# Preparations of three attentions moved under the input projection, and the second-table rows of the experts two heads behind the first-table rows

## The chip, the core and the metric

The kernel runs on one core of one Trainium2 chip. The metric is the device time of one execution in microseconds. The kernel before took 5281.24 us (median of 3 runs, 5279.34 to 5282.66).

## What is computed

A first block with two layers (feed-forward, three attentions with a gated merge, feed-forward) and a second block (mLSTM, gated delta rule, and a layer of product-key experts), for 512 tokens of width 1024 in float32. Of the first block, the change touches the input projection and what stands between it and two of the attentions:

```python
h = rms_norm(x, mix_norm[l])
(sb_q, sb_k, sb_v, mla_cq, mla_ckv, mla_kr, nsa_q, ck, cv, sk, sv, wk, wv,
 nsa_gate, merge_gate) = jnp.split(h @ w_in[l], offsets, axis=-1)
# mla
q = (rms_norm(c_q, q_norm) @ w_uq).reshape(B, S, MLA_HEADS, MLA_NOPE + MLA_ROPE)
kv = (rms_norm(c_kv, kv_norm) @ w_ukv).reshape(B, S, MLA_HEADS, MLA_NOPE + MLA_V)
q = rms_norm(q, gain_q)        # then rope of its last 32 columns; k the same
# nsa
q = rope(rms_norm(q_in.reshape(B, S, NSA_HEADS, hd), q_gain), pos)
k_cmp = rope(rms_norm(compress(cmp_k_in, cmp_pos_k, cmp_wk1, cmp_wk2), k_gain), ends)
p_cmp = masked_softmax(s_cmp, ends[None, :] <= pos[:, None])
```

The experts take, for each token and each of 8 heads, the 16 best of 16384 experts. Each of the 128 picks of a token is a row of 1024 numbers of a first table (`peer_u`, called u here) and one of a second (`peer_v`, v): the token's dot product with the u row, through a gelu, times the pick's softmax share among the head's 16 is the weight with which the v row is added to the token's output.

## The kernel before, in words

512 tokens are four blocks of 128 (`TB`), with a token on each partition. The code is written by hand for each engine; within a stage the engines wait on semaphores, and between stages all wait for each other (`core.next_stage()`).

**Input projection** (`in_projection`). First 8 steps with the columns of the stick-breaking attention's q and k. Then 6 steps of 372 columns each, token by row (`by_token`, L111): ScalarE (ACT) rounds the loaded weights to a high part (L639), VectorE (DVE) makes the low part (L678), TensorE (PE) multiplies in three products, and ACT and DVE copy two token blocks each out of PSUM, scaled (L644, L683). Two weight slots and two sets of four PSUM banks alternate, so that step n+2 may begin only when step n is copied out and its own weights are split.

**`mla_prepare`** is a stage of its own: squares of the compressed columns (ACT L761, L763), their roots, the scaling (DVE L853, L854), 12 transposes (PE L801), the copies with a gain (ACT L771), then for each block the two up-projections (PE L813, L816), copies out (ACT L787, L788), the head norms of q and k, the gain and the rotary turn (DVE L864 to L876, L838 to L842 for q; the same for k on GpSimd (POOL) L887, L888, L838 to L842), and the transposes by head (PE L831), which ACT copies (L778).

**`nsa_prepare`** is the same for the second attention: head norms (ACT L1194 to L1196, DVE L1272), for each block gain and turn (DVE L1299 to L1302, POOL L1335 to L1342) and transposes (PE L1247, L1252). Beside them the compressed keys and values: POOL copies the columns twice (L1325), PE transposes them (L1226), DVE adds positions (L1287), 64 matmuls give the hidden layer (PE L1233), and a short chain makes the key of 31 windows (DVE L1305 to L1316). **`compressed_attention`** follows in a further stage: 64 score matmuls (PE L1375), a softmax over all heads at once (DVE L1413 to L1429, ACT L1392), and 32 transposes (PE L1385), copied by ACT (L1397).

**`experts`** is the last stage. POOL issues one indirect DMA for each pick (`fetch`, L3258), which gathers a row of 4 KB for each of 128 tokens: 0.524 MB. There are 512 for u and 512 for v. Each table has a ring of 8 slots in SBUF; a fetch waits until its slot has been used. A pass p over eight rounds (heads) fetches the u rows of block p and, between them, the v rows of block p-1: so v lies one token block (8 heads) behind u, the first pass has u alone, and a fifth pass v alone. The indices of each round are copied to a fixed place first (`stage`, L3251). DVE takes the dot product with each u row (L3455) and between these picks the top 16 of the heads to come (L3390 to L3412). When a block's 128 dot products are there, ACT makes one exp and one gelu of all (L3358, L3363) and DVE the weights (`weigh`). ACT turns each weight into a 128x128 diagonal (L3338), PE multiplies it with the v row (L3306); in the last pass DVE adds two of each eight rows by itself (L3472).

## Time and profile before

| | |
|---|---|
| median of 3 runs | 5281.24 us (5279.34 to 5282.66) |
| the profiled execution, its own time | 5284.51 us |
| its span (first to last instruction) | 5282.7 us |
| mean granted TensorE clock | 0.923 |
| PE / DVE / ACT / POOL busy | 83% / 52% / 26% / 23% |
| input projection to attention, layer 1: `mla_prepare` | 544.0 to 617.7 us |
| `nsa_prepare`, `compressed_attention`, layer 1 | 672.9 to 727.7, 727.7 to 751.6 us |
| experts, from first to last fetch | 3764.3 to 5264.1 us |

Times are microseconds from the first instruction. A row of a timeline has the start, the duration, the engine, the line of the kernel, the operation, output<-input with the shapes, and how many were merged into the row; in brackets how long the engine was idle before it and what ended that. A row of windows has, for a stretch, the busy time and number of instructions of each engine, the granted TensorE clock as a share of 2.4 GHz, the mean busy share of the 16 DMA engines, and what they moved.

### The profile page before, as it was taken

Reading aid. Unit: us, or ns where it says so; the run is one execution under the profiler, and the core shown is the slowest. Engines: PE = TensorE matmul, PEld = TensorE weight load, DVE = VectorE, ACT = ScalarE, POOL = GpSimd, SP = SyncE. Lnnn points to the kernel's source line nnn. Section 1 sums busy time; section 2 is a strip of 40 time slices with the busy share of each in tenths; the row PEclk is TensorE's granted clock in tenths of the full one; section 3 lists DMA queues with packets and bytes.
Section 4 is the critical chain, followed back from the end, with each engine's and each line's share of the span. In section 5 each row is a group of like instructions: output and inputs, shape, how many; then the busy total and the mean of one; then the engine's idle time right before and its main releaser. Section 6 shows DMA issues by size and latency. Waiting matters only on the chain. (4 is left out here: it accounts for less than half of the span.)

```text
span 5282.7 us, 55615 instructions
## 1 busy us (share of the span) xinstructions
PE 4380.7 (83%) x19168; PEld 3120.8 (59%) x19168; DVE 2764.3 (52%) x4809; ACT 1377.7 (26%) x2479; POOL 1204.7 (23%) x1281
## 2 busy tenths in 40 slices
PE   7999768999999997699999997888406777677788
PEld 6889545878878886557788784786402222222233
DVE  4433558444344334585444336665796566565532
ACT  3222335232232222363322212323101111111121
POOL 0000212000000002120000000001356666666665
PEclk9999769999999998689999998889759999999999
DMA  3222001222322220003222220002599999999998
GB/s 117 95 82 92 11 18 43 95 86 95 103 88 95 96 79 34 18 7 107 90 92 100 80 96 5 1 1 92 198 324 364 365 354 370 353 372 370 362 351 316
DMA packets 199899, 794.84 MB, mean 150 GB/s; under 512 B 23728, under 2 KB 24240, under 8 KB 186544
## 3 DMA queue, kind: packets, MB, share of 16 engines
q0 software_dynamic: 147456, 536.94, 26.9%
q1 hardware_dynamic: 52272, 255.77, 13.8%
q8 instruction: 90, 1.47, 0.1%
q14 instruction: 81, 0.66, 0.0%
HBM read 790.52 MB, written 2.10 MB: 150 GB/s over the span
## 5 line engine op out<-in xcount | busy, mean ns | idle before, releaser
L3306 PE MATMUL bank<-arena 128*128 128x512 f32 x1920 | 960.9, 632 | 324.4 <-DMA arena<-peer_v,arena 261.2
L109 PE MATMUL bank<-arena_rounded,weights_rounded 128*128 128x512 f32 (+1 forms) x3072 | 1202.7, 392 | 17.1 <-DVE weights_rounded L1633 6.5
L111 PE MATMUL bank<-arena_rounded,weights_rounded 128*128 128x512 f32 (+1 forms) x3072 | 1198.6, 390 | 0.0
L3306 PEld LDWEIGHTS bank<-arena 128*128 128x128 f32 x1920 | 340.2, 194 | 941.6 <-DMA arena<-peer_v,arena 595.3
L110 PE MATMUL bank<-h_t_rounded,weights_rounded 128*128 128x512 f32 x1872 | 729.9, 390 | 0.0
L109 PEld LDWEIGHTS bank<-arena_rounded,weights_rounded 128*128 128x128 f32 x3072 | 577.7, 188 | 144.0 <-issue 9.4
L111 PEld LDWEIGHTS bank<-arena_rounded,weights_rounded 128*128 128x128 f32 x3072 | 577.5, 188 | 124.4
L3258 POOL DMA_INDIRECT arena<-peer_v,arena x512 | 483.5, 944 | 308.3 <-issue 162.0
L3258 POOL DMA_INDIRECT weights<-peer_u,arena x512 | 485.8, 949 | 206.0 <-issue 157.4
L110 PE MATMUL bank<-arena_rounded,weights_rounded 128*128 128x512 f32 (+1 forms) x1200 | 469.4, 391 | 0.0
L3338 ACT ACTIVATE arena<-const_sb,arena 128x128 f32<-128x128 f32 x480 | 174.2, 396 | 1068.0 <-issue 405.3
L887 POOL TENSOR_TENSOR arena<-arena,small 128x768 f32<-128x768 f32 x8 | 18.0, 2246 | 1766.4 <-DVE small L873 1766.4
L110 PEld LDWEIGHTS bank<-h_t_rounded,weights_rounded 128*128 128x128 f32 x1872 | 352.0, 188 | 74.4
L3455 DVE CUSTOM_DVE_ANT_0 weights<-weights,bank 128x1024 f32<-128x1024 f32 x256 | 311.1, 1215 | 130.5 <-DMA weights<-peer_u,arena 105.8
L3455 DVE CUSTOM_DVE_ANT_0 arena<-weights,bank 128x1024 f32<-128x1024 f32 x256 | 310.9, 1214 | 115.4 <-DMA weights<-peer_u,arena 94.9
L461 DVE TENSOR_TENSOR scratch<-bank,tail 128x512 f32<-128x512 f32 x88 | 60.8, 691 | 398.7 <-PE bank L111 398.7
L474 DVE TENSOR_TENSOR weights_rounded<-weights,weights_rounded 128x1024 fp32r<-128x1024 f32 x88 | 107.1, 1225 | 292.9 <-ACT weights_rounded L424 292.9
L110 PEld LDWEIGHTS bank<-arena_rounded,weights_rounded 128*128 128x128 f32 x1200 | 225.7, 188 | 46.9
L412 ACT CAST weights_rounded<-weights 128x2048 fp32r<-128x2048 f32 x80 | 152.9, 1911 | 297.9 <-PE bank L111 297.9
L2382 POOL TENSOR_TENSOR weights<-scratch 128x2048 f32<-128x2048 f32 x1 | 3.6, 3599 | 939.1 <-POOLq L2137 939.1
L455 DVE TENSOR_TENSOR weights_rounded<-weights,weights_rounded 128x2048 fp32r<-128x2048 f32 x80 | 183.3, 2292 | 31.4 <-ACT weights_rounded L412 31.4
L3294 PE MATMUL bank<-const_sb,h_t 128*128 128x128 f32 x32 | 6.2, 366 | 209.5 <-DVEq L3513 205.9
(490 smaller groups left out, 6146.2 us busy)
## 6 DMA issues: line engine op xcount, KB each, us to landing
weights<-ffn_wi SPq DMA_DIRECT2D x80, 1024.0 KB, 4.8
weights<-ffn_wo SPq DMA_DIRECT2D x88, 512.0 KB, 3.3
weights<-merge_w SPq DMA_DIRECT2D x48, 768.0 KB, 4.2
weights<-w_in_tok SPq DMA_DIRECT2D x12, 1488.0 KB, 6.6
weights<-w_in_fm SPq DMA_DIRECT2D x30, 512.0 KB, 3.2
arena<-ffn_wi SPq DMA_DIRECT2D x8, 1024.0 KB, 8.2
arena<-w_in_qk SPq DMA_DIRECT2D x16, 512.0 KB, 3.5
weights<-w_out SPq DMA_DIRECT2D x16, 512.0 KB, 4.4
```

Source lines behind the costliest of these rows:

```text
L109: nc.tensor.matmul(out, left[0], right[0], start=start, stop=False)
L110: nc.tensor.matmul(out, left[0], right[1], start=False, stop=False)
L111: return nc.tensor.matmul(out, left[1], right[0], start=False, stop=stop)
L412: nc.scalar.copy(flat(up_hi[i]), up_raw[i]).then_inc(up_hi_ready[i], 1)
L455: nc.vector.tensor_tensor(flat(up_lo[i]), up_raw[i], flat(up_hi[i]), ALU.subtract).then_inc(up_ready[i], 1)
L461: nc.vector.tensor_tensor(scaled_b, m.bank[:, 2 * i + 1, :], m.rate_row, ALU.mult).then_inc(b_scaled[i], 1)
L474: nc.vector.tensor_tensor(down_lo[i], down_raw[i], down_hi[i], ALU.subtract).then_inc(down_ready[i], 1)
L887: link(nc.gpsimd.tensor_tensor(k, k, per_head(key_scales[t % 2], QK_MLA), ALU.mult))
L3258: nc.gpsimd.indirect_dma_start(to[n], None, table, bass.IndirectOffsetOnAxis(ap=index[:, i * N + n:i * N + n + 1], axis=0))\
L3306: last = nc.tensor.matmul(m.bank[:, PE_BANK[t % 2] + b, :], diagonal[:, n, :], row_v[n][:, b * SEQ:(b + 1) * SEQ], start=False, stop=stop)
L3338: nc.scalar.activation(diagonal[:, n, :], m.ident, ACT.Copy, scale=weight).then_inc(diagonal_ready[n], 1)
L3455: v.tensor_tensor_reduce(out=junks[n % 2], in0=row_u[n], in1=wide(H_BANK[t % 2]), scale=1.0, scalar=0.0, op0=ALU.mult, op1=ALU.add, accum_ ...
```

## The change

It has two independent parts.

**The first block.** The token-major columns of the projection come in another order, so that the compressed columns of the first attention and the queries and keys of the second come out first; the six steps are written out instead of looped. Behind step 1 (counted from 0) ACT and DVE normalise the compressed columns, behind step 2 DVE scales and turns the queries of two blocks, behind 3 and 4 one block each, and POOL turns the keys. The loads of gains and up-projection weights move into this stage too. `mla_prepare` begins with its 12 transposes. ACT now squares q and k and folds the head gains into its copies (`copy_heads`) and into the rotary tables, so DVE has two reductions, the scaling and three turning operations for each block. `nsa_prepare` and `compressed_attention` are one stage: the compressed columns are turned by 32 matmuls straight from the projection's output, queries and keys are only transposed and copied, and the transposes of p are copied by ACT and DVE in turn over five banks. The 2 MB of `cmp_w1` load during the first attention.

On DVE, one block of the head norms in `mla_prepare` was before:

```order
L864 COPY arena<-arena 128x8x64
L865 COPY arena<-arena 128x8x32
L866 TENSOR_TENSOR scratch<-arena 128x768
L867 TENSOR_REDUCE small<-scratch 128x8
L868 TENSOR_TENSOR scratch<-arena 128x768
L869 TENSOR_REDUCE small<-scratch 128x8
...
L875 TENSOR_TENSOR arena<-arena,small 128x768
L876 TENSOR_TENSOR arena<-arena,small 128x768
L838 TENSOR_TENSOR arena<-arena,const_sb 128x256
L839 TENSOR_TENSOR arena<-arena,const_sb 128x256
L842 TENSOR_TENSOR arena<-arena 128x8x32
```

and is now (line numbers of the changed kernel):

```order
L979 TENSOR_REDUCE small<-arena 128x8
L980 TENSOR_REDUCE small<-arena 128x8
L981 TENSOR_SCALAR small<-small 128x8
L982 TENSOR_SCALAR small<-small 128x16
L984 RECIPROCAL small<-small 128x16
L987 COPY small<-small 128x8
L988 TENSOR_SCALAR small<-small 128x8
L989 TENSOR_TENSOR weights<-weights,small 128x768
L991 TENSOR_TENSOR arena<-weights 128x256
L992 TENSOR_TENSOR arena<-weights 128x256
L994 TENSOR_TENSOR weights<-arena 128x8x32
```

Two copies, two squarings and the gain's multiplication are gone from DVE.

**The experts.** All loops are written out; the fetch reads its index straight from `m.index`. A step is now a head (32 of them, `STEPS`), and the v rows of head s-2 (`LAG`) are fetched between the u rows of head s. So u alone is fetched for the first two heads and v alone for the last two. Exp, gelu and weights are made for each head: `open_head(s-1)` on ACT between the two halves of the diagonals of head s-2, and `weigh(s-1)` on DVE behind the 13th row of head s. Only the last two heads have rows that DVE adds. On ACT, in the steady part of the experts, every head now has, where before a whole block of 128 diagonals had one exp and one gelu:

```order
L3386 ACTIVATE arena<-const_sb,arena 128x128 x16
L3392 ACT_TABLE_LOAD
L3392 ACTIVATE arena<-arena 128x16
L3395 ACT_TABLE_LOAD
L3395 ACTIVATE arena<-arena,tail 128x16
```

On POOL, the first rounds and the first v row were before, with `stage` in each round and u alone up to the end of the first pass:

```order
L3251 COPY arena<-arena 128x16
L3258 DMA weights<-peer_u,arena 128x1024 x16
L3251 COPY arena<-arena 128x16
L3258 DMA weights<-peer_u,arena 128x1024 x16
```

and are now u alone for two heads (32 fetches and the first of the third) and then a v row behind each u row:

```order
L3326 DMA weights<-peer_u,arena 128x1024 x33
L3326 DMA arena<-peer_v,arena 128x1024
L3326 DMA weights<-peer_u,arena 128x1024
L3326 DMA arena<-peer_v,arena 128x1024
```

The core of the diff:

```diff
-TOK_SIZES = dict(sb_v=HW, cq=Q_LORA, ckv=KV_LORA, kr=ROPE, nq=HW, ck=KV_W, cv=KV_W, sk=KV_W, sv=KV_W, wk=KV_W,
-                 wv=KV_W, gate=BRANCHES * HEADS)
+TOK_SIZES = dict(cq=Q_LORA, ckv=KV_LORA, kr=ROPE, nq=HW, sk=KV_W, wk=KV_W, ck=KV_W, cv=KV_W, sb_v=HW, sv=KV_W, wv=KV_W,
+                 gate=BRANCHES * HEADS)
...
-            with act.Fori(0, tok_rounds - 1) as r:
-                for i in range(SLOTS):
-                    tok_copy(r, i)
-                    split_tok(r + 1, i)
-            for i in range(SLOTS):
-                tok_copy(tok_rounds - 1, i)
+            for step in range(TOK_STEPS):
+                tok_copy(step)
+                if step + SLOTS < TOK_STEPS:
+                    split_tok(step + SLOTS)
+                if step == 1:
+                    latent_squares()
+                elif step == 2:
+                    query_squares()
+                elif step == 3:
+                    window_squares()
...
+            def queries(t):
+                q = tok(m, "nq")[:, t, :].rearrange("p (h c) -> p h c", h=HEADS)
+                link(nc.vector.tensor_tensor(q, q, per_head(sums[:, t, 0:HEADS], HD), ALU.mult))
...
+                link(nc.vector.tensor_tensor(q, turn_q[:, 0], turn_q[:, 1], ALU.add))
...
+                if step + SLOTS < TOK_STEPS:
+                    split_tok(step + SLOTS)
+                if step == 1:
+                    latents()
+                elif step == 2:
+                    query_scales()
+                    dve.wait_ge(tables_ready, 1)
+                    queries(0)
+                    queries(1)
+                elif step == 3:
+                    window_scales()
+                    queries(2)
+                elif step == 4:
+                    queries(3)
...
+            for i, name in enumerate(("sk", "wk")):
+                pool.wait_ge(scales_ready, i + 1)
+                x = tok(m, name).rearrange("p t (g c) -> p t g c", g=GROUPS)
...
+                link(nc.gpsimd.tensor_tensor(x, x, scale, ALU.mult))
...
+                q, k = by_head(q_tok[t % 2]), by_head(k_tok[t % 2])
+                nc.scalar.copy(q.rearrange("p (b h) c -> p b h c", b=2), m.bank[:, 0:2, 0:384].rearrange("p b (h c) -> p b h c", h=4))
+                nc.scalar.copy(k[:, :, 0:HD], kv_of(0))
+                nc.scalar.copy(m.mla_v[:, t, :].rearrange("p (h c) -> p h c", h=HEADS), kv_of(1)).then_inc(up_copied, 1)
+                act.wait_ge(up_copied, t + 1)
+                nc.scalar.activation(squares[t % 2][:, 0:NQ], q_tok[t % 2], ACT.Square)
+                nc.scalar.activation(by_head(squares[t % 2][:, NQ:]), k[:, :, 0:HD], ACT.Square).then_inc(squared, 1)
...
-                link(nc.vector.tensor_tensor(sq, k_tok[t % 2], k_tok[t % 2], ALU.mult))
-                link(nc.vector.tensor_reduce(head_sums[:, 8:16], sq.rearrange("p (h c) -> p h c", h=HEADS), AX.X, ALU.add))
-                link(nc.vector.tensor_tensor(sq, q_tok[t % 2], q_tok[t % 2], ALU.mult))
-                link(nc.vector.tensor_reduce(head_sums[:, 0:8], sq.rearrange("p (h c) -> p h c", h=HEADS), AX.X, ALU.add))
...
                 link(nc.vector.tensor_tensor(q, q, per_head(head_sums[:, 0:8], QK_MLA), ALU.mult))
-                link(nc.vector.tensor_tensor(q, q, spread(head_gain[:, 0:QK_MLA], HEADS), ALU.mult))
-                rotate(nc.vector, link, q, t, turn[:, 0:2]).then_inc(q_ready, 1)
+                x = q[:, :, HD:QK_MLA]
...
-            pool.wait_ge(loaded, 32)
             for t in range(TB):
...
-                link(nc.gpsimd.tensor_tensor(k, k, per_head(key_scales[t % 2], QK_MLA), ALU.mult))
-                link(nc.gpsimd.tensor_tensor(k, k, spread(head_gain[:, QK_MLA:], HEADS), ALU.mult))
-                rotate(nc.gpsimd, link, k, t, turn[:, 2:4]).then_inc(k_ready, 1)
-                pool.wait_ge(k_ready, t + 1)
...
-                        last = nc.tensor.transpose(m.bank[:, 4 + 2 * i + g, t * P:(t + 1) * P], cmp_twice[i][:, t, g], m.ident[:])
+                        for odd in range(2):
+                            last = nc.tensor.matmul(m.bank[pair_half(odd), 4 + 2 * i + g, t * HD:(t + 1) * HD],
+                                                    tok(m, name)[:, t, g * HD:(g + 1) * HD], m.ident[:, odd::2], start=True, stop=True)
...
+            for t in range(3):
+                turn_queries(t)
             for kv in range(2):
-                to = m.bank[:, 3, kv * GROUPS * N_CMP:(kv + 1) * GROUPS * N_CMP]
+                pe.wait_ge(windows_ready, 4 * kv + 4)
...
+            turn_queries(3)
+            for t in range(3):
+                turn_keys(t)
             pe.wait_ge(hidden_ready, 1)
...
-            for i, name in enumerate(("ck", "cv")):
-                src = tok(m, name).rearrange("p t (g c) -> p t g c", g=GROUPS)
-                for j in range(2):
-                    last = nc.gpsimd.tensor_copy(cmp_twice[i][:, :, :, j * HD:(j + 1) * HD], src)
-                last.then_inc(cmp_copied, 1)
...
+            for i in range(1, 2 * TB, 2):
+                dve.wait_ge(turned, i + 1)
+                nc.vector.tensor_copy(*copy_place(i)).then_inc(p_copied_dve, 1)
...
+        mla_prepare(core, m)
...
-        nsa_prepare(core, m, at(a["cmp_w1"], l), at(a["nsa_small"], l), None)
-        core.next_stage()
-        compressed_attention(core, m)
+        nsa_prepare(core, m)
...
+    STEPS = TB * PH
+    LAG, AHEAD, PIECES = 2, LATE, 2
...
-            def stage(to, sem, t, r, i):
-                nc.gpsimd.tensor_copy(to[i], m.index[:, t, bass.ds(r * RING, RING)]).then_inc(sem, 1)
-                pool.wait_ge(sem, r + (t * ROUNDS + 1))
...
+                pool.wait_ge(used[n], use(step, i))
                 pool.sem_inc(granted, 1)
...
+                nc.gpsimd.indirect_dma_start(to[n], None, table, bass.IndirectOffsetOnAxis(ap=m.index[:, step // PH, at_:at_ + 1], axis=0))\
                     .then_inc(loaded[n], 16)
-            def round_(p, r, even):
-                if p < TB:
-                    stage(stage_u, staged_u, p, r, even)
...
                 for i in range(2):
                     for n in range(N):
-                        if p < TB:
-                            fetch(a["peer_u_2"], row_u, stage_u[even], used_u, loaded_u, p, r, i, n)
-                        if p >= 1:
-                            fetch(a["peer_v_2"], row_v, stage_v[even], used_v, loaded_v, p - 1, r, i, n)
...
-                    with pool.Fori(0, ROUNDS // 2) as g:
...
-                    for n in MULTIPLIED if t == TB - 1 else range(N):
-                        act.wait_ge(used_v[n], use(t, r, i))
-                        weight = acts[t % 2][:, bass.ds(r * RING + i * N + n, 1)]
-                        nc.scalar.activation(diagonal[:, n, :], m.ident, ACT.Copy, scale=weight).then_inc(diagonal_ready[n], 1)
+            def diagonals(step, i):
...
+                for n in multiplied(step):
+                    act.wait_ge(used_v[n], use(step, i))
+                    nc.scalar.activation(diagonal[:, n, :], m.ident, ACT.Copy, scale=place(step, i, n)).then_inc(diagonal_ready[n], 1)
+            def open_head(step):
+                if step >= PH - LATE:
+                    act.wait_ge(index_ready, step - (PH - LATE) + 1)
+                nc.scalar.activation(picked(step), picked(step), ACT.Exp).then_inc(exp_done, 1)
+                act.wait_ge(dotted, step + 1)
+                t = step // PH
+                nc.scalar.activation(head(acts, step), head(acts, step), ACT.Gelu, scale=m.rate_tok[:, t:t + 1]).then_inc(gelu_done, 1)
...
+            for s in range(1, STEPS + LAG):
+                if s >= LAG:
+                    act.wait_ge(weighted, s - LAG + 1)
+                    diagonals(s - LAG, 0)
+                if s <= STEPS:
+                    open_head(s - 1)
+                if s >= LAG:
...
                         for _ in range(PIECES):
                             next(meanwhile, None)
+                        if i == 1 and n == N // 2 and step >= 1:
+                            weigh(step - 1)
...
+            def weigh(step):
+                gate_sum = m.choose[:, 1728 + step % PH:1729 + step % PH]
+                dve.wait_ge(exp_done, step + 1)
+                link(v.tensor_reduce(gate_sum, picked(step), AX.X, ALU.add))
+                link(v.reciprocal(gate_sum, gate_sum))
+                dve.wait_ge(gelu_done, step + 1)
```

## Rows read from the trace of the kernel before

**Rows 1.** One of the costliest groups of the page (busy, mean ns | idle before).

```profile
L3258 POOL DMA_INDIRECT arena<-peer_v,arena x512 | 483.5, 944 | 308.3 <-issue 162.0
```

**Rows 2.** Windows, layer 1: projection, `mla_prepare`, `nsa_prepare`, `compressed_attention`.

```profile
470.00:500.00 30.00, 30.00 (x180) 30.00 (x179) 8.75 (x6) 5.53 (x6) 0.00 (x0) 1.00 0.28 102
...
544.00:617.70 73.70, 37.96 (x124) 25.20 (x125) 50.69 (x71) 22.50 (x56) 28.00 (x20) 0.70 0.06 19
...
672.90:727.70 54.80, 26.75 (x122) 24.28 (x122) 31.41 (x46) 15.39 (x30) 25.62 (x32) 0.54 0.11 42
727.70:751.60 23.90, 13.09 (x96) 11.89 (x97) 8.25 (x12) 6.71 (x10) 0.00 (x0) 0.54 0.00 1
```

**Rows 3.** Timeline of DVE in the projection's token-major steps.

```profile
502.79 3.26 DVE L678 TENSOR_TENSOR weights_rounded<-weights,weights_rounded 128x2976 fp32r<-128x2976 f32 x1 [7.61 <-ACT weights_rounded L639]
...
519.29 3.26 DVE L678 TENSOR_TENSOR weights_rounded<-weights,weights_rounded 128x2976 fp32r<-128x2976 f32 x1 [7.88 <-ACT weights_rounded L639]
526.40 1.12 DVE L683 TENSOR_SCALAR arena<-bank,tail 128x372 f32<-128x372 f32 x2 [3.85 <-PE bank L111]
```

**Rows 4.** Timeline of PE at the start of `mla_prepare`.

```profile
549.83 2.82 PE L801 MATMUL bank<-const_sb,arena 128*128 128x128 f32 x12 [7.22 <-DVE arena L854]
553.52 5.19 PE L813 MATMUL bank<-weights,arena 128*128 128x384 f32 x8 [0.87 <-ACT arena L771]
558.55 1.88 PE L816 MATMUL bank<-weights,arena 128*128 128x512 f32 x4
```

**Rows 5.** Timeline of DVE in `mla_prepare`: parts of the first block, start of the second.

```profile
562.41 0.43 DVE L864 COPY arena<-arena 128x512 f32<-128x512 f32 x1 [12.64 <-ACT arena L788]
...
564.07 0.95 DVE L867 TENSOR_REDUCE small<-scratch 128x8 f32<-128x768 f32 x1
...
569.05 2.11 DVE L876 TENSOR_TENSOR arena<-arena,small 128x768 f32<-128x768 f32 x1
571.19 1.91 DVE L838 TENSOR_TENSOR arena<-arena,const_sb 128x256 f32<-128x256 f32 x1
573.13 0.83 DVE L839 TENSOR_TENSOR arena<-arena,const_sb 128x256 f32<-128x256 f32 x1
...
574.86 0.83 DVE L864 COPY arena<-arena 128x512 f32<-128x512 f32 x1
```

**Rows 6.** Timeline of PE in `nsa_prepare` and `compressed_attention`.

```profile
686.55 13.88 PE L1233 MATMUL bank<-arena,weights 128*128 128x62 f32 x64 [8.76 <-DVE arena L1287]
...
701.79 1.12 PE L1247 MATMUL bank<-const_sb,arena 128*128 128x128 f32 x4
...
744.57 6.05 PE L1385 MATMUL bank<-const_sb,arena 128*31 128x128 f32 x32 [9.74 <-DVE arena L1429]
```

**Rows 7.** Timeline of all engines, same two stages.

```profile
680.19 1.28 ACT L1199 ACT_TABLE_LOAD   x1
...
681.29 5.12 DVE L1287 TENSOR_TENSOR arena<-bank,nsa_small_sb 64x496 f32<-64x496 f32 x8
...
720.68 0.28 DVE L1305 COPY arena<-bank 31x128 f32<-31x128 f32 x1
...
727.78 7.04 PE L1375 MATMUL bank<-cmp_kv,weights 64*128 64x31 f32 x64 [0.54 <-PEq L1182]
```

**Rows 8.** Windows, experts: first fetches; u alone; u and v; v alone.

```profile
3764.00:3846.00 82.00, 1.99 (x10) 1.59 (x8) 64.63 (x107) 0.11 (x1) 56.28 (x62) 0.50 0.97 371
...
3764.30:3962.60 198.30, 1.69 (x8) 1.29 (x7) 176.00 (x399) 1.59 (x2) 123.30 (x138) 0.50 0.92 338
3962.60:5071.50 1108.90, 793.55 (x1590) 277.69 (x1591) 664.88 (x1680) 151.91 (x404) 736.13 (x813) 0.96 0.95 363
5071.50:5264.10 192.60, 173.89 (x400) 71.63 (x399) 45.99 (x43) 39.80 (x101) 122.86 (x137) 1.00 0.95 355
```

**Rows 9.** Timeline of POOL in the experts, behind one of its stalls.

```profile
4069.72 0.94 POOL L3258 DMA_INDIRECT arena<-peer_v,arena  x1 [3.98 <-DMA weights<-w_in_tok]
```

**Rows 10.** Timeline of ACT in the experts.

```profile
4069.04 2.15 ACT L3338 ACTIVATE arena<-const_sb,arena 128x128 f32<-128x128 f32 x7 [9.40 <-DMA weights<-w_in_tok]
```

More of the change, by code:

```diff
@@ new lines, in query_squares @@
+            def query_squares():
+                columns_in(act, 2)
+                for t in range(TB):
+                    if t >= 2:
+                        act.wait_ge(summed, t - 1)
+                    nc.scalar.activation(squares[t % 2], tok(m, "nq")[:, t, :], ACT.Square).then_inc(squared, 1)
+                act.wait_ge(summed, TB - 1)
+                nc.scalar.activation(squares[0].rearrange("p (t c) -> p t c", t=TB), tok(m, "sk"), ACT.Square).then_inc(squared, 1)
+                act.wait_ge(mean_ready, 1)
+                nc.scalar.activation(of_qs, of_qs, ACT.Sqrt).then_inc(rooted, 1)
@@ L1235, in _ @@
             last.then_inc(hidden_done, 1)
+            turn_queries(3)
+            for t in range(3):
+                turn_keys(t)
             pe.wait_ge(hidden_ready, 1)
-            for kv in range(2):
+            for kv, (to, done) in enumerate((((KC, 128), kc_done), ((VC, 0), vc_done))):
+                if kv == 1:
+                    pe.wait_ge(q_copied, 3)
                 for g in range(GROUPS):
-                    last = nc.tensor.matmul(m.bank[0:N_CMP, 4, (kv * 2 + g) * HD:(kv * 2 + g + 1) * HD],
-                                            hidden[:, 2 * kv + g, :], w2[:, kv, :], start=True, stop=True)
@@ new lines, in _ @@
+            pe.wait_ge(k_copied, 1)
+            pe.wait_ge(kc_copied, 1)
+            for b in range(TB):
+                for h in range(HEADS):
+                    at_ = (b * HH + h // 2) * N_CMP
+                    last = nc.tensor.matmul(m.bank[:, SCORE + h % 2, at_:at_ + N_CMP], m.nsa_q[pair_half(h), h // 2, b * P:(b + 1) * P],
+                                            m.k_cmp[pair_half(h), h // HH, :], start=True, stop=True)
+            last.then_inc(score_done, 1)
+            pe.wait_ge(scaled, 1)
@@ new lines, in _ @@
+            pe.wait_ge(k_copied, TB)
+            pe.wait_ge(vc_copied, 1)
+            for b in range(TB):
+                for e in range(2):
+                    i = 2 * b + e
+                    if i >= len(P_BANKS):
+                        before = i - len(P_BANKS)
+                        pe.wait_ge(p_copied_dve if before % 2 else p_copied_act, before // 2 + 1)
+                    for j in range(HH):
+                        at_ = (b * HH + j) * N_CMP
+                        last = nc.tensor.transpose(m.bank[0:N_CMP, P_BANKS[i % len(P_BANKS)], j * P:(j + 1) * P],
+                                                   scores[:, e, at_:at_ + N_CMP], m.ident[:])
+                    last.then_inc(turned, 1)
@@ L1845, in rows, with column @@
         return np.broadcast_to(v[:, None, :], (L, P, v.shape[-1]))
+    def column(n):
+        out = np.ones((L, P, 1), np.float32)
+        out[:, :HD, 0] = f(n)[:, :HD]
+        return out
     w_in = f("w_in")
     n_tok = 2 * HW + TOK_W
+    ends = 2 * HW + np.cumsum([TOK_SIZES[n] for n in TOK_GIVEN])
+    given = {n: w_in[:, :, e - TOK_SIZES[n]:e] for n, e in zip(TOK_GIVEN, ends)}
     gates = w_in[:, :, n_tok:].reshape(L, DK, P, BRANCHES, DK, P).transpose(0, 4, 3, 2, 1, 5).reshape(L, DK, BRANCHES, P, -1)
@@ L3236, in wide, with use, multiplied, place @@
         return m.bank[:, b:b + 2, :].rearrange("p b c -> p (b c)")
[L3238 to L3244 removed]
+    def use(step, i):
+        return 2 * step + i + 1
+    def multiplied(step):
+        return MULTIPLIED if step >= STEPS - LAG else range(N)
+    def place(step, i, n):
+        return acts[step // PH % 2][:, step % PH * RING + i * N + n:step % PH * RING + i * N + n + 1]
+    def head(of, step):
+        return of[step // PH % 2][:, step % PH * RING:(step % PH + 1) * RING]
+    def picked(step):
+        return m.picked[:, step // PH, step % PH * RING:(step % PH + 1) * RING]
     with nc.Block() as block:
@@ L3248, in _, with fetch @@
         def _(pool):
-            def stage(to, sem, t, r, i):
-                nc.gpsimd.tensor_copy(to[i], m.index[:, t, bass.ds(r * RING, RING)]).then_inc(sem, 1)
-                pool.wait_ge(sem, r + (t * ROUNDS + 1))
-            def fetch(table, to, index, used, loaded, t, r, i, n):
-                pool.wait_ge(used[n], use(t, r, i))
+            def fetch(table, to, used, loaded, step, i, n):
+                at_ = step % PH * RING + i * N + n
+                pool.wait_ge(used[n], use(step, i))
```

813 lines of the change are left out of this document (377 added, 436 removed).

## Prediction

> **What bounds the kernel now.** I read the page's costliest groups first, then windows over the stages that the change touches, then the timelines inside them, because the share of busy time says nothing of a stage with its own limit. Three things are to be seen.
>
> The token-major steps of the projection are PE's: in [rows 2] PE is busy 30.00 of 30 us at full granted clock, DVE 8.75, ACT 5.53, POOL 0. So there is room for other engines' work. How tight the hand-overs are is in [rows 3]: the last weight split begins at 519.29, ends at 522.55, and DVE then idles 3.85 us until PE finishes the step. Anything that makes a split over 3.85 us late stops PE.
>
> Behind it, `mla_prepare` (73.7 us), `nsa_prepare` (54.8) and `compressed_attention` (23.9) are chains through several engines, with PE busy only about half of the time [rows 2]: in the first PE starts after 7.22 us of idle time [rows 4], and then DVE's chain sets a pace of 12.45 us for each of four blocks [rows 5]. The second layer has the same stages with the same lengths. So what leaves these chains is saved whole, twice.
>
> The experts are held by the transfers: the DMA engines are busy 0.92 to 0.95 of every phase and no other engine is busy throughout [rows 8]. A fetch occupies POOL only 0.944 us [rows 1]. The rates per fetch of 0.524 MB are: u alone 198.3 us for 128, 1.549 us each; but the first 64, with no choosing on DVE beside them, in 82 us, 1.28 each; u and v together 1108.9 us for 768, 1.444 each; v alone 192.6 for 128, 1.505 each. In the paired phase POOL stalls 29 times for over 2.5 us, 116 us together, as in [rows 9].
>
> **The change, part by part.**
>
> *Projection.* Behind step 2 DVE gets 5 reductions and two blocks of 4 operations. Priced by the reduction of 0.95 in [rows 5] and about 1 us for each operation of 512 columns, with 2 us for small ones and waits on ACT: 4.8 + 8 + 2 = 15 us. It starts behind the split that ends at 506.05 [rows 3], so it ends near 521; then come a copy (1.1) and the split (3.26), done near 525.4, against 526.40, when PE needs it. It just fits: **0**. If each of the 8 operations took 2.11 us, as the slowest in [rows 5], it would end 8.9 us later, and PE would wait 8 us; that is the upper end. Nothing is gained here, since PE does the same matmuls. ACT's squares and POOL's turning of keys lie in idle time of the same steps; their cover ends with the sixth step, where nothing of them is left. SP's extra loads (1.3 MB) stand in its queue ahead of the weights for step 2; it loads one of 1.5 MB per step of 16 us, so they are hidden too.
>
> *`mla_prepare`*, from its start. Transposes 2.82, two copies done near 3; the up-projections were 5.19 + 1.88 [rows 4] behind an idle PE with the clock low in this stage (0.70 in [rows 2]); now PE comes straight from a full stage, so I take 4.7 for both: 7.7. ACT's three copies and two squarings, each of the size of the 0.43 us copy in [rows 5] up to twice it, 3.4: 11.1. A DVE block is then 2 reductions (1.90), the scaling (0.96, the shape of the reduction), three turning operations (1.91 + 0.83 + 0.83), and 5 small ones with a root on ACT between them, 2.5: 8.9. Four blocks 35.7, PE's last transposes, copies and the stage's end 4.4. Sum 51, against 73.7: **-23**. Ends: without contention (0.83 for 1.91) and with 1.5 us for the small ones, a block is 6.9 and the stage 42.7, -31; with the clock low, and a block of 11 because ACT's copies stand ahead of its roots, 62.6, -11.
>
> *`nsa_prepare` with `compressed_attention`*, 78.7 us before. 32 small matmuls at the pace of [rows 6] (13.88 / 64 = 0.217): 6.9. Half of the positions' addition, 5.12 / 2 [rows 7]: 2.6. Hidden layer 13.9. Then the last query turn and three key turns, which PE has ahead of the key matmuls, 1.1 + 3 x 1.4 from the 1.12 in [rows 6]: 5.3, and 0.5 for those matmuls. The window keys' chain and its transposes, 720.68 to 727.78 [rows 7]: 7.1. Scores 7.04, softmax 734.86 to 744.57: 9.7. Transposes 6.05 and the end 1.0: 7.1. Sum 60, against 78.7: **-19**. The per-block work of 4 x 6.6 us has gone under the projection; late next is PE's turning between hidden layer and keys. Ends: -24 (the turns fall into the 2.6 us wait) and -13 (the addition is waited for whole, the banks' copies lag).
>
> *Experts.* Fetches stay 1024 and bytes too. u alone 32 x 1.28 = 41, pairs 960 x 1.444 = 1386, v alone 32 x 1.505 = 48: 1475, against 1500: **-25**. The choosing on DVE, which slowed u alone to 1.549, now lies beside pairs, where DVE had 60% of its time in use [rows 8]. The 64 staging copies go from POOL, priced 0 since the transfers hold the pace. ACT gets two table loads of 1.28 [rows 7] and two small activations for each head, 3.3 us in a head of 32 x 1.444 = 46 us, where it was busy 14% [rows 8]. The new wait: ACT's diagonals of head s wait for `weigh(s)` behind row 13 of head s+1; the v rows that need them are fetched from the start of head s+2, so 3 to 4 rows, some 9 to 11 us, are in hand. ACT is seen to be late by 9.40 us before a burst of seven diagonals [rows 10]. That is just inside. I take 0 for it. Ends of the part: -45, if the rate of the pairs falls by 0.02 us, and +20.
>
> The weight of ACT's switches is where the Trainium skill speaks against this change. The row shows 1.28 us for a load [rows 7]. ScalarE: Activation LUTs, section What ACT_TABLE_LOAD costs, adds a drain of about 1.38 us to each switch. By it the two switches of a head would be 5.3 us instead of 2.6, still inside a head's idle time, but off the slack above.
>
> *Sum:* 2 x (-23) + 2 x (-19) - 25 = -109. The profiled execution took 5284.5 us, which gives 5175.5; it lies 3.3 above the median, so **5172 us**.
>
> **The rivals.**
>
> *Gates late (13%).* ACT's lateness [rows 10] and its 3.3 us come together, the diagonals miss their v rows, the v slots stay taken, and POOL, whose queue holds u and v in turn, holds back u as well. 1 to 2 us for each of 32 heads: +32 to +64, so near 5217. For it: ACT waits now on DVE in each head. Against: 9 to 11 us in hand.
>
> *The same, deciding (4%): slower than before.* If each head's weights come over 3.4 us too late, 32 heads cost over 109 us and eat the whole gain; at 5 us, 160 us, the time is 5332. It would need a lateness of 13 us on average in every head, and [rows 10] has one of 9.40 in a burst.
>
> *Preparations not hidden (9%).* The late split costs 8 us per layer, and the two chains give only 11 and 13: 2 x (8 - 11 - 13) - 25 = -57, so 5224.
>
> *The stalls go (7%).* The 29 in the paired phase hold 116 us of idle POOL [rows 9]. If they come of POOL's loops and the reading of indices through registers, straight code removes half or all: -58 to -116, so 5056 to 5114. For: POOL waits there although rows had been used long before. Against: the transfers stand still in them too, and stalls fall in the straight rounds of the first pass as well. The Trainium skill has the rule behind this rival: Runtime: NRT & Kernel Launch, section Instruction fetch mechanics, says that a taken branch out of the fetched window stops an engine until its code is there, and that kernels prefer unrolling for that. By that rule the time would be this rival's; the stalls in straight rounds speak against it here.
>
> *It does not do what it says (1%).* v two heads behind u needs weights of a head in time; the order of the rows is fixed by POOL's queue, so this can't fail except as a wait.
>
> **How the numbers follow.** The forecast has 66%; its own range is 5145 to 5200. The range 5130 to 5222 adds the sum of good ends that is likely to fall together (2 x -29, 2 x -24, -45: -151, 5130) and the milder part of the late gates and of the preparations not hidden; what is left out are the stalls gone, slower than before, and half of each tail, some 19%. About 0.2% (10.6 us) is what a measurement can tell from no change. Faster: all but the deciding rival and a little around it, 93%; same 3%; slower 4%.
>
> **What would show it.** Right: projection steps with PE still busy throughout and no idle time before the sixth; `mla_prepare` near 51 us with DVE's pace at 9; the joined stage near 60; in the experts 32 fetches of u, then pairs at 1.44 us, first to last fetch 1475 us. Wrong: PE waiting on L740's split; PE waiting on the diagonals of L3386 rather than on v rows; POOL waiting on PE for a v slot every head; or a paired rate other than 1.42 to 1.46, which would make the experts' term wrong by 10 us for each 0.01.

## The result and the profile after

The changed kernel takes 5127.99 us (median of 8 runs, 5123.89 to 5134.37), the kernel before beside it 5282.25 us (5279.34 to 5287.56): a ratio of 0.9709, 95% interval 0.9699 to 0.9720. That is 154 us less, where 109 were forecast, and 2 us below the lower end of the range of 5130 to 5222.

The profiled execution has a span of 5126.8 us. Where the time came from, by the first score matmul of an attention or the first fetch, in the two traces:

| us from the first instruction | before | after | gained so far |
|---|---|---|---|
| first attention starts, layer 1 | 617.71 | 591.14 | 26.6 |
| second attention starts, layer 1 | 751.62 | 690.88 | 60.7 |
| third attention starts, layer 1 | 845.48 | 784.77 | 60.7 |
| first attention starts, layer 2 | 2106.21 | 2016.10 | 90.1 |
| second attention starts, layer 2 | 2239.83 | 2113.78 | 126.1 |
| first fetch of the experts | 3764.31 | 3634.44 | 129.9 |
| last fetch | 5263.1 | 5105.5 | 157.6 |

So the first block gave some 126 us against 84 forecast, the experts 28 against 25. The 4 us between layer 2 and the first fetch lie in stages that the change does not touch: from the start of the second attention of layer 2 to the first fetch, the 14 traces of this document have 1518.6 to 1524.9 us, so 4 us is what such executions differ by. The 28 us are of two traces as well. From first to last fetch, the eight traces with v two heads behind u take 1471.0 to 1484.8 us (median 1478), the four with the experts of before 1498.8 to 1507.8 (median 1505).

The windows of the changed stages of layer 1 answer to [rows 2]: the projection, `mla_prepare`, and the joined stage (columns as there):

```profile
470.00:500.00 30.00, 30.00 (x179) 30.00 (x179) 11.18 (x17) 8.59 (x30) 1.85 (x4) 1.00 0.29 102
...
543.90:591.10 47.20, 32.56 (x124) 21.30 (x124) 23.39 (x44) 24.73 (x43) 9.32 (x8) 0.82 0.00 1
645.50:690.90 45.40, 29.66 (x292) 25.54 (x292) 21.32 (x39) 12.34 (x19) 0.00 (x0) 0.77 0.00 1
```

TensorE is still busy for 30.00 of 30 us under the added work. `mla_prepare` went from 73.7 to 47.2 us, and the joined stage takes 45.4 where its two parts took 78.7. The third column from the end is the granted clock: 0.77 in the joined stage, where it was 0.54 in both of its parts [rows 2].

TensorE's timeline in the joined stage shows what the clock means (L1323 transposes of the compressed columns, L1332 hidden layer, L1358 scores, L1372 transposes of p):

```profile
646.32 2.09 PE L1323 MATMUL bank<-const_sb,arena 128*64 128x64 f32 x64 [0.93 <-PEq L1037]
...
651.05 7.36 PE L1332 MATMUL bank<-arena,weights 128*128 128x62 f32 x64 [1.18 <-DVE arena L1428]
...
667.56 6.41 PE L1358 MATMUL bank<-cmp_kv,weights 64*128 64x31 f32 x64 [0.39 <-ACT cmp_kv L1395]
683.71 6.13 PE L1372 MATMUL bank<-const_sb,arena 128*31 128x128 f32 x32 [9.74 <-DVE arena L1469]
```

The same 64 matmuls of the hidden layer took 13.88 us in [rows 6] and take 7.36 here. Look at the brackets ahead of them: 8.76 us of idle TensorE there, 1.18 here. The windows of this stage give the clock at each place:

```profile
651.00:658.00 7.00, 6.95 (x62) 6.95 (x63) 2.52 (x4) 0.89 (x1) 0.00 (x0) 1.00 0.00 0
658.00:664.00 6.00, 6.00 (x54) 3.69 (x55) 2.79 (x6) 1.76 (x4) 0.00 (x0) 1.00 0.00 0
...
668.00:674.00 6.00, 5.97 (x60) 5.83 (x58) 0.00 (x0) 0.72 (x1) 0.00 (x0) 0.52 0.01 3
```

The granted clock is 1.00 (2.4 GHz) up to the window keys' chain, and near 0.50 (1.2 GHz) for most of the scores, after TensorE had been idle for 2.57 us in that chain.

A block of `mla_prepare` on DVE answers to [rows 5]:

```profile
553.74 0.95 DVE L979 TENSOR_REDUCE small<-arena 128x8 f32<-128x768 f32 x1 [10.11 <-ACT arena L966]
...
556.61 1.83 DVE L989 TENSOR_TENSOR weights<-weights,small 128x768 f32<-128x768 f32 x1
558.47 0.72 DVE L991 TENSOR_TENSOR arena<-weights 128x256 f32<-128x256 f32 x1
...
560.24 0.95 DVE L979 TENSOR_REDUCE small<-arena 128x8 f32<-128x768 f32 x1
...
572.51 0.95 DVE L979 TENSOR_REDUCE small<-arena 128x8 f32<-128x768 f32 x1 [5.90 <-ACT arena L966]
...
580.23 0.95 DVE L979 TENSOR_REDUCE small<-arena 128x8 f32<-128x768 f32 x1 [1.35 <-ACT arena L966]
```

A block takes 6.5 us, not the 8.9 of the sum: the first turning operation takes 0.72 where 1.91 was carried over from [rows 5]. But the blocks do not follow each other without a gap, as the sum had them: before the third, DVE waits 5.90 us for ACT's squares (L966), and ACT for TensorE's up-projections, before the fourth 1.35.

The experts, as in [rows 8] (u alone, pairs, v alone):

```profile
3634.40:3679.80 45.40, 4.44 (x26) 4.25 (x24) 33.58 (x55) 2.13 (x4) 31.15 (x34) 0.54 0.94 359
3679.80:5058.00 1378.20, 985.17 (x1972) 350.10 (x1972) 829.80 (x2107) 267.49 (x611) 905.46 (x958) 0.95 0.96 366
5058.00:5106.40 48.40, 42.50 (x93) 17.67 (x93) 12.32 (x16) 12.35 (x29) 30.95 (x33) 0.96 0.95 351
```

45.4 + 1378.2 + 48.4 = 1472 us, against 1475 forecast; a fetch in pairs takes 1378.2 / 960 = 1.436 us. The stalls of [rows 9] did not go with straight code: in the paired phase POOL is idle for over 2.5 us 44 times, 166 us together. That phase is longer than it was; the comparison at equal length is e8 below.

### The profile page after: what moved, and what is told of

The parts are those of the page before. It is cut to its first block and busy times, and to the rows that moved or that the text cites. A ratio compares the mean times of both kernels' runs of the same rounds, so it can differ in the third digit from the quotient of the medians.

```text
span 5126.8 us, 55048 instructions
## 1 busy us (share of the span) xinstructions
PE 4410.2 (86%) x19408; PEld 3110.4 (61%) x19408; DVE 2711.6 (53%) x4849; ACT 1467.2 (29%) x2612; POOL 1142.5 (22%) x1177
## 5 line engine op out<-in xcount | busy, mean ns | idle before, releaser
L3362 PE MATMUL bank<-arena 128*128 128x512 f32 x2016 | 1024.6, 638 | 408.9 <-DMA arena<-peer_v,arena 322.7
L3362 PEld LDWEIGHTS bank<-arena 128*128 128x128 f32 x2016 | 360.3, 196 | 1069.1 <-DMA arena<-peer_v,arena 667.7
L110 PEld LDWEIGHTS bank<-arena_rounded,weights_rounded 128*128 128x128 f32 x1200 | 226.0, 188 | 47.2
L424 ACT CAST weights_rounded<-weights 128x1024 fp32r<-128x1024 f32 x88 | 91.9, 1053 | 303.8 <-PE bank L111 303.8
```

Source lines behind the costliest of these rows:

```text
L110: nc.tensor.matmul(out, left[0], right[1], start=False, stop=False)
L424: nc.scalar.copy(down_hi[i], down_raw[i]).then_inc(down_hi_ready[i], 1)
L3362: last = nc.tensor.matmul(m.bank[:, PE_BANK[t % 2] + b, :], diagonal[:, n, :], row_v[n][:, b * SEQ:(b + 1) * SEQ], start=False, stop=stop)
```

## The experiments

Twelve kernels ran in three groups, each group on one chip beside the kernel before, which took 5296, 5293 and 5291 us there. Kernels are therefore compared by their ratio to before; 0.001 is 5.3 us. The changed kernel is at 0.9709. Where traces are compared, spans between two instructions are.

**Are there two parts that add? (e1, e2)** e1 is the kernel before with the changed function `experts`; e2 is the changed kernel with that function of before.

> The kernel before with the changed experts alone. The parts add: -28 us against before (1472 us from first to last fetch instead of 1500), so 5254. If the experts gain more than the two traces show because a shifted start changes their transfers, another figure, -20 or -45.

> The changed first block with the experts of before. The parts add: -126 to -130 us against before, so 5154. Together with e1 the two should give the -154 of the whole change within 3 us; a remainder over 5 us would mean that the parts act on each other.

Measured: e1 5265.48 us, ratio 0.9940 (0.9924 to 0.9957), -32 us. e2 5166.43, ratio 0.9754 (0.9733 to 0.9775), -130. Sum -162, against -154, with intervals of 9 and 11 us to either side: the parts add within what this can tell. The surplus over the forecast is in the first block.

**Is it the clock? (e3, e4, e5)** Two theories of the joined stage: it gained because TensorE came through it at 2.4 GHz, or because there are fewer hand-overs. e3 holds TensorE back ahead of the hidden layer in the changed kernel:

```diff
+            pe.wait_ge(idled, 12)
             for kv in range(2):
                 pe.wait_ge(windows_ready, 4 * kv + 4)
...
+            for n in range(12):
+                if n:
+                    pool.wait_ge(idled, n)
+                nc.gpsimd.tensor_copy(m.z[:, 5568:6592], m.scratch[:, 0:1024]).then_inc(idled, 1)
```

> The changed kernel, with TensorE held for about 9 us before the hidden layer of the joined stage, by 12 copies of GpSimd into a free place. Theory of the clock: the hidden layer takes 13.9 us instead of 7.4 and the turning behind it about 8 instead of 4.2, on top of the delay of 9: +17 to +20 us per layer, +34 to +40 against the changed kernel (5128), so about 5165. Theory of the structure: the delay alone, +9 per layer, 5146.

Measured: 5177.16 us, ratio 0.9775 (0.9759 to 0.9791): 35 us over the changed kernel (30 over its repetition e11). TensorE's timeline in e3:

```profile
645.65 1.53 PE L1309 MATMUL bank<-const_sb,arena 128*128 128x128 f32 x12
656.86 13.91 PE L1335 MATMUL bank<-arena,weights 128*128 128x62 f32 x64 [9.68 <-POOL arena L1482]
```

Between stage entry and hidden layer it lost 13.22 - 4.73 = 8.5 us by the wait itself; but the second attention starts 62.5 us after the first transposes (706.19 - 643.64, and the same in layer 2), where it was 44.6. So 9.5 us per layer are clock: 6.5 in the hidden layer (13.91 for 7.36), the rest nearly all in the turning behind it. The theory of structure, the delay alone, would have given 17 us for both layers, not 35.

The other way round, e4 and e5 keep TensorE busy in that wait of the kernel before:

```diff
             last.then_inc(cmp_turned, 1)
+            for n in range(34):
+                nc.tensor.transpose(m.bank[:, 0, n % 4 * P:(n % 4 + 1) * P], m.ident[:], m.ident[:])
             pe.wait_ge(w1_loaded, 16)
```

> The kernel before, with 34 useless transposes on TensorE in the wait of nsa_prepare between the transposes of the compressed columns and the hidden layer (their output is overwritten later). Theory of the clock (the joined stage gained 15 us more than forecast because TensorE came into it without a gap and kept 2.4 GHz): the 64 matmuls of the hidden layer take 7.4 us instead of 13.9, in both layers, so -10 to -13 us against before. Theory of the structure (the gain came of fewer hand-overs): 0, or a few us more where the filler runs past the end of the wait.

e4 measured 5288.48, ratio 0.9988 (0.9979 to 0.9998), and its trace says that the test had missed its condition:

```profile
673.60 3.99 PE L1229 MATMUL bank<-const_sb 128*128 128x128 f32 x34
682.59 13.88 PE L1235 MATMUL bank<-arena,weights 128*128 128x62 f32 x64 [5.00 <-DVE arena L1289]
```

The filler took 0.117 us each and left 5.00 us idle; the hidden layer is at 13.88 as before. It says nothing between the theories, though it shows a hidden layer at half clock behind 5.00 us of idle TensorE. e5 is the same with 76 in place of 34.

> The kernel before, with 76 useless transposes of TensorE instead of the 34 of e4, which had ended 5.00 us before the hidden layer and left it at 13.88 us. Now they last about 9 us, up to the hidden layer. Theory of the clock: the 64 matmuls take 7.4 us, so -10 to -13 us for the two layers, against before; the later waits of the stage (4 us each) let the clock fall again, so nothing more. Theory of the structure: 0.

Measured: 5273.62, ratio 0.9968 (0.9955 to 0.9980), -17 us. From the first to the second attention it took 127.4 and 126.9 us in the two layers, against 133.9 and 133.6 before: -13.2 by the trace. TensorE's timeline:

```profile
678.40 8.69 PE L1229 MATMUL bank<-const_sb 128*128 128x128 f32 x76
687.50 7.33 PE L1235 MATMUL bank<-arena,weights 128*128 128x62 f32 x64 [0.41 <-DVE arena L1289]
...
701.79 1.11 PE L1249 MATMUL bank<-const_sb,arena 128*128 128x128 f32 x4 [4.94 <-DVE arena L1304]
```

Nothing of the computation had changed, and the hidden layer takes 7.33 us. After the next wait of 4.94 us the transposes are at their slow 1.11 again, as in [rows 6]. For the hidden layer and the turning behind it the clock is shown, from both sides.

**Can more be had of it? (e6, e12)** e6 fills five waits of TensorE in each layer of the changed kernel, in banks that are free there:

```diff
-                    pe.wait_ge(ready, t + 1)
                     if t >= 1:
                         pe.wait_ge(heads_copied, 4 * (t - 1) + i + 1)
+                    if i == 0:
+                        keep_busy(4, (26, 0, 26, 36)[t])
+                    pe.wait_ge(ready, t + 1)
...
             turn_keys(3)
+            for n in range(16):
+                nc.tensor.transpose(m.bank[:, 1, n % 4 * P:(n % 4 + 1) * P], m.ident[:], m.ident[:])
             pe.wait_ge(kc_ready, 1)
...
             last.then_inc(score_done, 1)
+            for n in range(76):
+                nc.tensor.transpose(m.bank[:, 3, n % 4 * P:(n % 4 + 1) * P], m.ident[:], m.ident[:])
             pe.wait_ge(scaled, 1)
```

> The changed kernel, with useless transposes of TensorE in five of its waits in each layer: three in mla_prepare ahead of the transposes of q (26, 26, 36), in the joined stage ahead of the window keys (16) and under the softmax (76). Theory of the clock: the scores take 3.2 us instead of 6.4, and the two attentions behind, whose first 20 us run at half clock, start at full clock and gain about 8 us each: -15 to -20 us per layer, -30 to -40 against the changed kernel. If only gaps and not the clock mattered, 0 or slightly slower, by the filler that runs past a wait.

Measured: 5124.85, ratio 0.9686 (0.9669 to 0.9702), 12 us below the changed kernel's. The expectation of -30 to -40 is missed.

The first fetch, at 3626.6 instead of 3634.4, says little: in the seven traces that have this first block without filler it lies anywhere from 3627.4 to 3637.2. In layer 1 the same code takes 44.6 to 47.3 us from the first transposes of `mla_prepare` to the attention, and the first attention takes 52.0 to 55.2, with a granted clock in its second 10 us of 0.71 in e7 and 0.50 in the changed kernel. The joined stage, from its first transposes to the second attention, takes 44.6 in all of them. So the filler's gain is better read from the four stretches that it touches, from first transposes to attention. They add up to 178.3 to 181.0 us in the seven traces, and to 171.7 in e6: 7 to 9 us less.

What gained were the transposes of p, 3.66 us in both layers instead of 6.13 and 6.57, the head transposes of `mla_prepare`, and the scores of layer 2 alone. TensorE's timeline at the scores of layer 1 and of layer 2:

```profile
662.03 0.30 PE L1357 MATMUL bank<-const_sb,arena 31*128 31x31 f32 x2 [0.66 <-DVE arena L1456]
662.73 6.08 PE L1366 MATMUL bank<-cmp_kv,weights 64*128 64x31 f32 x64 [0.39 <-ACT cmp_kv L1405]
...
2082.59 0.30 PE L1357 MATMUL bank<-const_sb,arena 31*128 31x31 f32 x2 [0.66 <-DVE arena L1456]
2083.29 3.76 PE L1366 MATMUL bank<-cmp_kv,weights 64*128 64x31 f32 x64 [0.39 <-ACT cmp_kv L1405]
```

In layer 1 the clock fell before the scores in spite of the filler, in layer 2 it did not, with the same idle times ahead of them. The attentions still begin slowly: the windows of e6 at the start of the first attention are

```profile
591.00:600.00 9.00, 8.29 (x35) 5.90 (x36) 4.81 (x19) 4.40 (x23) 0.00 (x0) 0.56 0.50 208
600.00:610.00 10.00, 10.00 (x54) 6.43 (x53) 5.37 (x16) 4.23 (x16) 0.00 (x0) 0.71 0.01 2
```

with short gaps at the end of the stage before (2.23 us ahead of the last filler, 1.44 at the change of stage). So a busy TensorE in the stage before was not enough to have the next one start at full clock, and I can't say from these runs why the clock fell there. e12 has shorter fillers where e6 ran past the wait (62 and 24 for 76 and 36); e11 is the changed kernel again, beside it.

> The fillers of e6 shortened where they ran past the wait (62 instead of 76 under the softmax, 24 instead of 36 ahead of the last turn of q). e6 took 8 us off the experts' start by the trace; with 1 to 1.5 us less of overrun in each layer, -8 to -13 us against e11. If the shorter filler lets the clock fall before the attentions, -4 or less.

> The changed kernel itself, beside the others on the same chip: 0.971 of before.

Measured: e12 5121.73 us, ratio 0.9680 (0.9664 to 0.9696); e11 5136.28, ratio 0.9718 (0.9700 to 0.9737). The ratio of e12 is 0.0038 below that of e11, or 20 us, and their intervals don't overlap, though only 0.0004 lie between them. The four stretches take 167.8 us in e12, so 10 to 13 less than in the seven traces without filler, in line with the 8 to 13 expected. What the time shows beyond that isn't explained by the filler: the profiled execution of e12 is the slowest of its four (5131.27 us) and has the longest way from first to last fetch of the eight (1484.8), so it shows nothing of a gain there. e12 and e6 can't be told apart by their times (0.9680 and 0.9686). TensorE in e12, under the softmax:

```profile
666.77 9.61 PE L1370 MATMUL bank<-const_sb 128*128 128x128 f32 x62
676.59 3.68 PE L1382 MATMUL bank<-const_sb,arena 128*31 128x128 f32 x32 [0.20 <-DVE arena L1479]
```

**What makes the experts' gain? (e7, e8)** The distance of the v rows behind the u rows is the constant `LAG`, 2 heads in the change. e7 has 3, e8 has 8, the distance of before, with all else of the changed experts. Only the place of the transposes of h had to follow:

```diff
-    LAG, AHEAD, PIECES = 2, LATE, 2
+    LAG, AHEAD, PIECES = 8, LATE, 2
...
-                if step % PH == LAG and 1 <= step // PH < TB - 1:
-                    t = step // PH
+                if (step + LAG) % PH == 4 and 1 <= (step + LAG) // PH < TB - 1:
+                    t = (step + LAG) // PH
...
             weigh(STEPS - 1)
+            finish(TB - 2)
```

(the last line in e8 alone).

> The changed kernel with the v rows three heads behind the u rows instead of two; the transposes of h move one head earlier among the v rows. By the row rates: 16 more fetches of each kind alone and 32 fewer in pairs, 0 to +3 us. If late gates cost anything at two heads (rival of the prediction), three heads take it away: -10 us or more.

> The changed kernel with the v rows eight heads behind, the distance of the kernel before, all else of the changed experts kept (straight code, gates for each head, no staging copies). If the shorter lag is the gain, as forecast: +25 us against the changed kernel. If straight code and the missing copies are, 0 to +5.

Measured: e7 5136.91, ratio 0.9709 (0.9692 to 0.9725): no difference. e8 5161.62, ratio 0.9751 (0.9734 to 0.9767): 22 us slower than the changed kernel. From first to last fetch e8 takes 5140.1 - 3634.4 = 1506 us, the kernel before 1499, and e2, which has the experts of before, 1507. So written-out code, the direct index and the missing copies give nothing that shows; the shorter distance is the gain. Nor does straight code take the stalls away at equal length: in the paired phase of e8 (1105 us) POOL stalls 33 times, 138 us together, in the four traces with the experts of before (1107 to 1113 us) 27 to 31 times, 112 to 121 us.

**How much slack have the gates? (e9, e10)** e9 makes ACT do the table loads of each head twice:

```diff
+                for n, func in enumerate((ACT.Exp, ACT.Gelu)):
+                    nc.scalar.activation(squares[:, 0:TOP], m.ident[:, 0:TOP], func).then_inc(again, 1)
+                    act.wait_ge(again, 2 * step + n + 1)
```

> The changed kernel with a useless exp and a useless gelu, of 16 columns into a free place, behind the gelu of each head: ACT has four table loads for each head instead of two, 3.3 us more before the second half of the diagonals. If the slack of ACT holds, as forecast: 0 to +3 us against the changed kernel. If ACT's gates are on the path (rival: gates late): up to 3.3 us for each of 32 heads, +50 to +105.

Measured: 5136.23, ratio 0.9712 (0.9695 to 0.9728), no difference beside e11: from first to last fetch e9 takes 1477.8 us and e11 1477.9, so 32 more pairs of switches cost nothing that shows. ACT's timeline in e9 at one head's weights shows the loads one behind the other, and then a burst of eight diagonals:

```profile
4344.32 1.28 ACT L3393 ACT_TABLE_LOAD   x1
4345.62 0.21 ACT L3393 ACTIVATE arena<-arena 128x16 f32<-128x16 f32 x1
4345.85 1.28 ACT L3396 ACT_TABLE_LOAD   x1
4347.15 0.31 ACT L3396 ACTIVATE arena<-arena,tail 128x16 f32<-128x16 f32 x1
4347.47 1.28 ACT L3398 ACT_TABLE_LOAD   x1
...
4350.54 2.45 ACT L3387 ACTIVATE arena<-const_sb,arena 128x128 f32<-128x128 f32 x8
```

e10 makes the weights three rows later:

```diff
-                        if i == 1 and n == N // 2 and step >= 1:
+                        if i == 1 and n == N - 1 and step >= 1:
```

> The changed kernel with the weights of a head made behind row 16 of the next head instead of row 13, 3 rows or 8.6 us later. The forecast gave the diagonals 9 to 11 us in hand: 0 to +10 us against the changed kernel. If ACT were late by 9 us in most heads, the slack would be gone in each: +3 us or more for each of 30 heads, +90.

Measured: 5137.05, ratio 0.9709 (0.9693 to 0.9726): nothing that shows; from first to last fetch it is 1483.9 us, inside the 1471.0 to 1484.8 of its kind. What TensorE's matmuls with the v rows waited for in e10 (the view of the line, us and times) first names ACT here, and hardly:

```profile
  DMA arena<-peer_v,arena: 793.9, 576
  issue: 702.5, 1407
  ACT arena L3386: 10.2, 3
```

In the changed kernel ACT is not in this list at all.

## Why the prediction was wrong, point by point

*Projection, 0:* right. TensorE is busy throughout, DVE's last split ends at 524.10 where 525.4 was reckoned, 2.1 us before TensorE needs it.

*`mla_prepare`, -23:* -26.6 in layer 1, -29.4 in layer 2 with what lies between. The size is near, but two errors offset each other. A DVE block measured 6.5 us instead of 8.9, near the good end that the text had named with 6.9; on the other side the sum let DVE set the pace throughout, and it waited 5.90 and 1.35 us for ACT. From the first block to the last one's end that makes 32.9 us, where 35.7 were forecast. TensorE's part was as forecast, 2.85 + 1.88 us for the first up-projections instead of 7.07. The wait before the third block is 3.12 us in layer 2, which is where that layer gained more.

*`nsa_prepare` with `compressed_attention`, -19:* this step failed. It gained 34 us in each layer, outside the -13 to -24 given for it. (From the first attention to the second it is 34.2 and 35.9 us; 2 of the latter lie in the attention itself, whose granted clock in layer 2 was 0.62 in its second 10 us, where it had been 0.50.) Step by step, forecast and measured in layer 1: transposes 6.9 and 2.1; the wait for the addition 2.6 and 2.7; hidden layer 13.9 and 7.2; turning and key matmuls 5.8 and 4.8; window keys' chain 7.1 and 4.4; scores 7.0 and 6.4; softmax 9.7 and 9.7; transposes and end 7.1 and 7.2. Three things carry the 15 us.

First, the hidden layer and with it part of the turning were priced at durations that the row of before had at half clock; yet for `mla_prepare` the same text had taken TensorE's work at full clock ("now PE comes straight from a full stage"), and the stage in question follows an attention at full clock too. The two terms were off by 7.7 us together (19.7 forecast, 12.0 measured), and e3, which sends them back to half clock, costs 9.5 us per layer. Second, the 32 turning matmuls (64 records of 0.033 us in the trace) took 0.065 us each, where 0.217 had been carried over from the hidden layer's matmuls. Half clock is a part of that too: at full clock these take 7.36 / 64 = 0.115. Third, the chain gained 2.7 us. The table load of 1.28 us for the root is still there, but DVE waits 0.67 us for the root where it waited 3.07: in the kernel before, ACT had two copies of turned rows (0.58 us each) to make ahead of the load. No run changes that order alone.

*Experts, -25:* right in mechanism and in the sum: -28 by the two traces, -32 in e1, and 26 to 27 between the medians of all traces of either kind. Within the sum, u alone took 45.4 us instead of 41 and the pairs 1378 instead of 1386; other executions with v two heads behind have 1.442 to 1.452 us for a fetch in pairs, near the 1.444 forecast. e8 shows the mechanism to be the one given, e9 and e10 that the slack of the gates is larger than the 9 to 11 us reckoned.

*The rivals.* Gates late: nothing of it, e9 and e10. Its deciding form, slower than before: neither. Preparations not hidden: no. The stalls go: no, e8 has straight code, no fewer of them, and is no faster from first to last fetch than before. The rule of the Trainium skill on unrolling (Runtime: NRT & Kernel Launch, Instruction fetch mechanics), by which that rival stood, made no difference here. The drain that it adds to a table switch (ScalarE: Activation LUTs, What ACT_TABLE_LOAD costs) is not in these rows: the load is 1.28 us, and the activation starts 0.02 us behind it; e9's price of zero holds either way.

*The range* ended at 5130, the sum of -29 and -24 per layer for the two stages and -45 for the experts. The joined stage alone went 10 us per layer beyond the best that was given for it. With what was measured, 26.6 + 34.2 in layer 1, 29.4 + 35.9 in layer 2, 3.8 ahead of the first fetch and 27.8 in the experts, the last fetch comes 157.6 us earlier; the medians differ by 154.

## What to carry to other kernels

Before a TensorE row is carried over into another order of work, read the granted clock of its window and the idle time in its bracket: behind a wait of 5 us the same matmuls took 13.9 us, behind one of 1.2 us 7.4. A stage that lost its waits gained twice here, and filling a wait with useless matmuls just up to its end was worth 13 us in the kernel before (e5) and 10 to 13 in the changed one (e12). Where two streams of gathers bound the time, as here, look at how long one of them runs alone: two heads of distance were as good as three and 22 us better than eight. Small activations with table loads on an engine with 80% idle time cost nothing that shows. And where executions of one kernel differ by several us, compare the stretch that the edit touches, not an instant far behind it.

## What the runs showed of the hardware

- In the kernel before, filler on TensorE that ended 5.00 us before the hidden layer left it at half clock (13.88 us); filler up to 0.41 us before it brought 7.33 us (e4, e5).
- Transposes with a 128x128 identity took 0.114 to 0.117 us each when they were issued in a row mostly or wholly at full clock (3.99 us for 34 in e4, 3.00 for 26 in e6, 8.69 for 76 in e5); 76 under the softmax took 11.09 us, across a stretch at half clock (e6).
- Filling the waits of a stage did not make the next stage start at full clock: 0.56 in the first 9 us of the first attention (e6). Inside a stage the same filler, with the same 0.66 and 0.39 us of idle TensorE behind it, kept the clock up in layer 2 (64 score matmuls in 3.76 us) and not in layer 1 (6.08 us in e6, 6.03 in e12).
- POOL's stalls of over 2.5 us in a paired phase of 1105 to 1113 us are 27 to 31 with loops (112 to 121 us) and 33 without (138 us, e8), with nearly the same rate of fetches; what causes them stays open.
